# All modulation columns of the first norm multiplied by TensorE, VectorE's half of the column sums taken out

## The diff under test

All eight row tiles of a column go through TensorE, each a one-column matmul with `silu(c)` that accumulates in PSUM; `acol`, its semaphore and VectorE's functions for it are gone. TensorE now waits for both loads of a kind, and for `silu(c)` once. The sixteenth load of the weights, which takes the place of the first in a ring of 15 tiles, waits for the end of block 0 on TensorE instead of the first `acol`.

```diff
-                    sp.wait_ge(acol_done, 1)
+                    sp.wait_ge(mod_mm, 1)
...
-                pe.wait_ge(acol_done, 2 * r + 2)
+                if r == 0:
+                    pe.wait_ge(s_silu, 1)
                 for kind in range(2):
-                    u = 4 * r + 2 * kind + 1
-                    pe.wait_ge(bulk_in[u % 8], 16 * (u // 8 + 1))
+                    for u in (4 * r + 2 * kind, 4 * r + 2 * kind + 1):
+                        pe.wait_ge(bulk_in[u % 8], 16 * (u // 8 + 1))
                     for i in range(2):
                         o = ps[:, 4 + r, 2 * i + kind:2 * i + kind + 1]
-                        for k in range(4):
-                            pe.matmul(o, adab[u % NADA][:, k, i * P:(i + 1) * P], csil[:, 4 + k:5 + k], start=k == 0, stop=False)
-                        mm = pe.matmul(o, acol[2 * (r % 2) + kind][:, i * P:(i + 1) * P], const("ones", n=1),
-                                       start=False, stop=True)
+                        for k in range(KD):
+                            u = 4 * r + 2 * kind + k // 4
+                            mm = pe.matmul(o, adab[u % NADA][:, k % 4, i * P:(i + 1) * P], csil[:, k:k + 1], start=k == 0,
+                                           stop=k == KD - 1)
                 mm.then_inc(mod_mm, 1)
...
-            def column(r, kind, k):
-
-                o = acol[2 * (r % 2) + kind][:, :]
-                u = 4 * r + 2 * kind
-                if k == 0:
-                    dve.wait_ge(bulk_in[u % 8], 16 * (u // 8 + 1))
-                    if r >= 2:
-                        dve.wait_ge(mod_mm, r - 1)
-                w, c = adab[u % NADA][:, k, :], csil[:, k:k + 1]
-                if k == 0:
-                    link(dve.tensor_scalar(o, w, c, None, ALU.mult))
-                elif k < 3:
-                    link(dve.scalar_tensor_tensor(out=o, in0=w, scalar=c, in1=o, op0=ALU.mult, op1=ALU.add))
-                else:
-                    dve.scalar_tensor_tensor(out=o, in0=w, scalar=c, in1=o, op0=ALU.mult, op1=ALU.add).then_inc(acol_done, 1)
-
-            def block(r):
-
-                for kind in range(2):
-                    for k in range(4):
-                        column(r, kind, k)
...
                 dve.tensor_copy(xT[:, k, META:T2], ps[:, 5 + k % 2, :]).then_inc(xt_done, 1)
-                column(0, k // 4, k % 4)
...
             split_lo(1)
-            block(1)
             dve.wait_ge(rs_done, 1)
...
-            block(2)
             modulation(1)
...
-            block(3)
             modulation(2)
```

More of the change, by code:

```diff
@@ L274, in emit @@
         tab = at("tab", [P, 4, T1], TAB)
-        acol = [at(f"acol{i}", [P, 256], TAB + 8192 + 1024 * i) for i in range(4)]
         posi = at("posi", [P, T1], TAB + 12288, I32)
@@ L384, in emit @@
         bulk_in = [sem(f"bulk_in{i}") for i in range(8)]
-        s_cst2, s_pos, s_c, acol_done = sem("s_cst2"), sem("s_pos"), sem("s_c"), sem("acol_done")
+        s_cst2, s_pos, s_c = sem("s_cst2"), sem("s_pos"), sem("s_c")
         xsq_done, diag_done, rs_mm = sem("xsq_done"), sem("diag_done"), sem("rs_mm")
```

## What the kernel has to compute

```python
mod = jax.nn.silu(c) @ w_ada[l] + b_ada[l]          # (1, 1024) @ (1024, 6144)
sh1, sc1, g1, sh2, sc2, g2 = jnp.split(mod, 6, axis=-1)
h = rms_norm(x, g_mix_norm[l]) * (1.0 + sc1[:, None]) + sh1[:, None]
proj = h @ w_in[l]
...
```

## Where the time went without the edit

| | |
|---|---|
| median of 3 runs | 1938.28 us (1931.82 to 1939.86) |
| the profiled execution | 1932.27 us, span 1930.5 us |
| TensorE matmul busy | 1856.4 us (96%) |
| VectorE busy | 1088.6 us (56%) |
| ScalarE busy | 740.3 us (38%) |
| chain that ended last, by engine | PE 88%, DVE 4%, ACT 3%, DMA 3%, issue 2% |
| mean granted clock of TensorE | 0.969 |

### One profiled run, no edit

One profiled execution on the slowest core, in us unless ns is written; L12 is line 12 of the kernel. 1 busy time (PEld: TensorE's weight loads), 2 busy tenths in 40 slices (PEclk: granted clock), 3 DMA queues, 4 the chain that ended last, 5 costly groups with the idle time before them and its releaser, 6 DMA issues.

```text
span 1930.5 us, 31975 instructions
## 1 busy us (share of the span) xinstructions
PE 1856.4 (96%) x12569; PEld 1641.9 (85%) x12569; DVE 1088.6 (56%) x1718; ACT 740.3 (38%) x1061; POOL 282.6 (15%) x289
## 2 busy tenths in 40 slices
PE   7999889989999999899999999999999899999997
PEld 6776655668888887799999989989999799999995
DVE  6556465576663679447745563433753566645632
ACT  3367464255332332423222543326422544322313
POOL 1012275130000004040024143310100000000000
PEclk8999889999999999899999999989999899999998
DMA  9353311643333333244333722223543132332321
GB/s 306 99 120 93 115 34 34 207 87 88 98 98 98 87 90 96 81 132 132 117 94 93 236 78 78 72 82 96 146 126 87 44 87 87 93 99 82 97 77 43
DMA packets 320275, 198.39 MB, mean 103 GB/s; under 512 B 51159, under 2 KB 303702, under 8 KB 320166
## 3 DMA queue, kind: packets, MB, share of 16 engines
q1 hardware_dynamic: 303520, 154.63, 28.4%
q0 software_dynamic: 9104, 29.02, 5.1%
q10 hardware_dynamic: 7542, 13.23, 1.8%
HBM read 177.23 MB, written 17.24 MB: 101 GB/s over the span
## 4 chain that ended last, share of the span: by engine, by line
PE 88%; DVE 4%; ACT 3%; DMA 3%; issue 2%; SPq 0%; DVEq 0%; ACTq 0%
PE ps L1257 67%; PE ps L1652 3%; DMA ring<-in_w_ada_dram 2%; PE ps L1711 1%; PE ps L1730 1%; PE ps L1300 1%; PE ps L1469 1%; PE ps L1636 1%; PE ps L1329 1%; PE ps L1504 1%; PE ps L1488 1%; PE ps L1632 1%; PE ps L1317 1%; DVE asum L1946 1%; PE ps L1620 1%
## 5 line engine op out<-in xcount | busy, mean ns | idle before, releaser
L1257 PE MATMUL ps<-zhi,whi 128*128 128x264 f32 (+1 forms) x2176 | 686.4, 315 | 20.7 <-DVE zlo L1809 18.8
L1257 PE MATMUL ps<-zhi,wlo 128*128 128x264 f32 (+1 forms) x2176 | 674.8, 310 | 0.0
L1257 PE MATMUL ps<-zlo,whi 128*128 128x264 f32 (+1 forms) x2176 | 673.3, 309 | 0.0
L1257 PEld LDWEIGHTS ps<-zhi,whi 128*128 128x128 f32 x2176 | 415.7, 191 | 53.0 <-issue 20.7
L1257 PEld LDWEIGHTS ps<-zlo,whi 128*128 128x128 f32 x2176 | 416.3, 191 | 22.3 <-issue 3.1
L1257 PEld LDWEIGHTS ps<-zhi,wlo 128*128 128x128 f32 x2176 | 415.3, 191 | 19.2
L1799 DVE TENSOR_TENSOR wlo<-stage,whi 128x1024 fp32r<-128x1024 f32 x256 | 327.4, 1281 | 165.0 <-ACT whi L789 159.3
L789 ACT ACTIVATE whi<-stage 128x1024 fp32r<-128x1024 f32 x256 | 269.4, 1054 | 333.3 <-PE ps L1257 290.3
L1257 PE MATMUL ps<-ghi,whi 128*128 128x264 f32 (+1 forms) x528 | 169.8, 322 | 0.0
L1257 PE MATMUL ps<-ghi,wlo 128*128 128x264 f32 (+1 forms) x528 | 169.7, 321 | 0.0
L1257 PE MATMUL ps<-glo,whi 128*128 128x264 f32 (+1 forms) x528 | 169.6, 321 | 0.0
(11 more groups left out here) (367 smaller groups left out, 2813.0 us busy)
## 6 DMA issues: line engine op xcount, KB each, us to landing
stage<-in_w_up_dram SPq DMA_DIRECT2D x88, 512.0 KB, 3.8
stage<-in_w_in_dram SPq DMA_DIRECT2D x74, 512.0 KB, 4.0
ring<-in_w_ada_dram POOLq DMA_DIRECT2D x32, 512.0 KB, 4.5
stage<-in_w_down_dram SPq DMA_DIRECT2D x32, 512.0 KB, 3.6
adab<-in_w_ada_dram SPq DMA_DIRECT2D x16, 512.0 KB, 7.1
stage<-in_w_down_dram SPq DMA_DIRECT2D x16, 384.0 KB, 3.2
stage<-in_w_o_dram SPq DMA_DIRECT2D x8, 512.0 KB, 3.6
stage<-in_ssm_w_glu_dram SPq DMA_DIRECT2D x8, 512.0 KB, 3.6
```

Source lines behind the costliest of these rows:

```text
L1257: last = pe.matmul(out, w(a, k), x(k, t0, t1), start=(k == 0 and a is whi and x is x_hi), stop=(k == ks - 1 and a is wlo))
```

## Forecast, written ahead of the run

TensorE was taken as the chain from about 20 to 68 us. Delays of 1.0 + 5.1 + 5.1 + 5.1, about 16 us, on 1938.28 us gave 1954, stated as 1953 us, range 1944 to 1960.

## Timing with the edit

New time over old: 1.0085, so slower.

The changed kernel takes 1953.45 us in the median (1949.76 to 1957.83, 4 runs), the kernel before 1938.61 us (1931.82 to 1939.86, 4 runs). The ratio is 1.0085, with a 95% interval of 1.005 to 1.0119: slower by some 15 us. The profiled execution took 1949.76 us (before: 1932.27 us).

A forecast was written before the change was run, and what follows sets the result against it.

The forecast's parts named there:

- extra instructions at the low clock, 5.1 us a block: In TensorE's blocks 1 to 3, 24 more narrow matmuls each run at 0.213 us, adding 5.1 us per block.
- 3 us gained at the start, block 0 ending about 1 us later: At the start, removing VectorE's sums gains 3 us; block 0 starts earlier but ends about 1 us later than before.
- nothing later gives it back: Behind the four blocks, nothing was found that returns the loss of about 16 us.
- The sum of 16 us: Over the four blocks, delays of 1.0 + 5.1 + 5.1 + 5.1 us, about 16 us in all.
- The strongest rival: Early TensorE work without VectorE waits keeps the clock high, giving 1936 us; chance of within 0.5% was 0.13.

## Looking back

### Why the prediction was right, and where its terms were off

Predicted were 1953 us (1944 to 1960) and slower; measured 1953.45 us. The outcome and the main mechanism were right; three terms were off, one was missing, and the hit to half a microsecond is luck.

**The main cause.** The changed kernel is slower because TensorE, which is never idle there, got 96 more one-column matmul instructions, and most of their time passes at the low clock. A block is the column sums of 256 features; TensorE spends 40 matmul instructions on it before and 64 after. The four blocks took 17.9 us more, 0.186 us for each of the 96, nearer to the 0.213 us of an instruction at the low clock than to the 0.112 us at full clock. With TensorE's half of the change alone (VectorE still forming its sums) the kernel took 1.0122 (1.0105 to 1.0139) of before. With VectorE's half alone (its sums out, five matmuls per column as before, three row tiles left out) it took 0.9984 (0.9971 to 0.9997). So all of the loss is TensorE's work, and freeing VectorE returns only a small part.

**How much is clock, how much is count.** With every one-column matmul of the changed kernel given 128 equal columns, at the same number of instructions, the granted clock stays at 1.00 through the blocks and the kernel takes 1928.27 us, 0.9971 of before (0.9956 to 0.9985); the changed kernel took 1.0085. The first job behind the blocks then starts at 68.5 us instead of 89.8: 21.3 us of low clock in the changed kernel. The same done to the kernel before moves that job from 70.2 to 62.4 us: 7.8 us. Thus of the 19.6 us by which the change delays the job, 21.3 - 7.8 = 13.5 us are added low clock and 68.5 - 62.4 = 6.1 us are what the longer blocks cost with both kernels wide, net of VectorE's part. The split is rough, as the widened kernel before still had its first block partly at the low clock (6.2 us, where its last took 4.5). In the whole kernel's time less of the second part is left: widened, the kernel before took 0.9958 (0.9942 to 0.9974) of before and the changed kernel 0.9971, and these intervals overlap. So the larger part of the measured loss is the clock.

**Step: extra instructions at the low clock, 5.1 us a block.** Right in size for block 1 (13.4 us instead of 8.3, all at a granted clock of 0.50). Blocks 2 and 3 grew by 4.0 and 4.8 us, less than forecast, since part of the extra instructions still lay ahead of the fall. Worked out from 0.112 and 0.213 us an instruction, it is an estimate that some 50 of the 64 in block 2 and 43 in block 3 ran at full clock.

**Step: 3 us gained at the start, block 0 ending about 1 us later.** Of the terms in the sum this was the one most wrongly sized: block 0 began only 0.7 us sooner and ended 3.3 us later. Its length grew by 4.0 us, as the step implies, so the miss is in the start. From the first transpose to block 0 it took 7.9 us instead of 9.8, so the freed VectorE is worth 1.9 us there; the rest went because the input x arrived at 12.81 instead of 11.61 us in the profiled execution. Why it did is not shown; in the five experiments x arrived at 11.77 to 12.36 us.

**Step not in the sum: the products behind the blocks.** They took 2.4 us more. Those behind block 1 began at the low clock before as well, but kept it longer: 5.1 us at a clock of 0.50.

**Step: nothing later gives it back.** The sum of 16 us was 19.6 us at the end of the blocks, 3.3 us too little. The spans differ by 17.5 us and the medians by 14.8 us, so something did come back. The job behind the blocks waits the same 1.81 us for ScalarE in both kernels, so that wait absorbed nothing; in the traces the distance moves with the clock later in the kernel. It is 17.9 us at the end of the attention scores (314.6 and 332.5 us) and 20.5 us at 924.8 and 945.3 us. In the stretch that follows, with TensorE busy all the time, the kernel before took 137.3 us at a mean granted clock of 0.95 and the changed one 134.3 us at 0.97, for the same number of instructions (1265), and the distance is 17.5 us behind it. Why the clock differed there was not isolated. So the sum missed 3.3 us in the blocks and 2.1 us came back later in these two traces, which no term had foreseen; that the two nearly cancel is why 1953 came so close.

**The strongest rival: early work without waits for VectorE keeps TensorE's clock high (1936 us).** It fell. TensorE was busy 15.4 of 15.4 us between 31 and 46.4 us, matmuls and weight loads alike, with a granted clock of 0.50. The Trainium skill ("TensorE: Matmul & The Clock Gate", section "What's actually happening") says that the gate sets the clock by how busy the engine has been recently; taken by the busy time of the profile, this would have kept the clock full, and the measurement decides against that reading. What did keep it full here was the width of the moving operand, 64 or 128 columns, at equal busy time; then the kernel took 0.9977 and 0.9971 of before, a little less than the rival's 1936 of 1938.28 us (0.9988).

### What to carry to other kernels

Here float32 matmuls of one moving column, each with new weights, cost twice over: at full clock each takes as long as one of 128 columns, and a run of them brought TensorE's clock down for itself and for the wide products that followed. Before moving small sums from a free VectorE to a TensorE that is the chain, price them at the low clock (here 0.21 us an instruction) and compare with the wait that it removes (here 1.9 us at the start). If such a run must stay on TensorE, try a repeated moving operand first: here it brought the changed kernel from 1.0085 to 0.9971 of the kernel before, about 1.1%, with no fewer instructions.

### What the runs showed of the hardware

- At full clock a float32 matmul instruction with 128 new weight columns takes the same time for 1, 64 and 128 moving columns: ten with one column took 1.11 us in the kernel before (45.92 to 47.03 us in its chain of waits, 0.111 each), 64 with 64 columns 7.09 us, 64 with 128 columns 7.14 us. At the low clock one with one column takes 0.213 us. The Trainium skill ("TensorE: Matmul & The Clock Gate", section "LDWEIGHTS (loading the stationary operand)") puts a weight load at its number of columns divided by 1.2, in ns, which is 107 ns for 128 columns. The trace agrees at full clock in the spacing, 0.111 us from one instruction to the next (the record of a single load lasts 0.19 us and overlaps its neighbours); at the low clock the spacing is 0.213 us.
- Full busy time does not mean full clock: the granted clock was 0.50 with TensorE busy all of 15.4 us, nearly all in one-column matmuls, and 1.00 with the same instructions at 64 or 128 columns.
- A small gain of time can be lost to the clock: with VectorE's sums out and the number of matmuls as before, the first products started 2.5 us sooner. In that execution the clock was 0.50 from 25.3 to 41.1 us, the products took 7.02 us instead of 5.67 and the next block 6.18 instead of 4.54, and the job behind the blocks started at 70.60 instead of 70.19 us.
